# Hybrid decoder layer on 8 cores: order of the first phase, place of the sample tile of v, bank of the scan's states

## The diff under test

The first phase takes the xbc units in another order: blocks 0 to 7 of the first and then of the second quarter, then blocks 8 to 11 of both, then the third and fourth quarter as before. Tables say behind which unit each row tile is normed and turned, and where the units of z and the rows of dt stand. A fourth row buffer is added; the weights of xbc 4 and 5, of z 0 and 1 and the constants are loaded later, and four more row tiles are asked for ahead of the small constants. In the second phase the small matmuls on dt stand some units later. In the scan state(n) writes to bank 4, which front uses too, and the third phase puts one unit of other work between front(n+1) and state(n). In v the sample tile comes thirteenth of 17, and what waited for the sample tile waits for other tiles. Left out below: the loops over the v tiles, which go by V_TILES on every engine, with their buffers by place in that list, and the last lines on the fourth row buffer.

```diff
@@ -173,7 +173,7 @@
     C0 = 16 * 1056
-    xt = [mixf[:, C0 + i * 1024:C0 + (i + 1) * 1024] for i in range(3)]
+    xt = [mixf[:, C0 + i * 1024:C0 + (i + 1) * 1024] for i in range(3)] + [view(common, 1024)]
     xsb = [mix[:, (C0 + 3072 + i * 512) * 2:(C0 + 3072 + i * 512) * 2 + 1024] for i in range(2)]
@@ -267,7 +267,7 @@
         if kind == "v":
-            return P.at("v", 16, n // 2)
+            return P.at("v", 15, n // 2)
         if kind == "xbc":
@@ -302,6 +302,21 @@
+    UNITS = [(c, q) for lo, hi in ((0, 8), (8, 12)) for q in range(2) for c in range(lo, hi)] + [(c, q) for q in (2, 3) for c in range(12)]
+    MEAN_AT = {t: t - 4 if t < 8 else 12 * (t // 4 - 1) + (0, 2, 4, 5)[t % 4] for t in range(4, 19)}
+    TURN_AT = {t: MEAN_AT[t] + 3 for t in range(4, 19)}
+    Z_AT = {18: (0, 0), 20: (1, 0), 22: (0, 1), 24: (1, 1), 31: (0, 2), 34: (1, 2), 41: (0, 3), 44: (1, 3)}
+    DT_AT = {(20, 24, 32, 40)[t // 4] + t % 4: t for t in range(16)}
+    def tiles_at(table, u):
+        return [t for t in sorted(table) if table[t] == u]
+    V_TILES = list(range(12)) + [16] + list(range(12, 16))
     def width(i):
@@ -309,15 +324,12 @@
         units += [("q", c, q) for c in range(4) for q in range(5)]
-        return spread(units, range(16))
-
-    def spread(units, steps):
-        parts = [(p, n) for n in steps for p in ("front", "state", "out")]
         seq, done = [], 0
-        for k, part in enumerate(parts):
-            upto = len(units) * (k + 1) // len(parts)
-            seq.append(part)
-            seq += units[done:upto]
+        for n in range(16):
+            seq += [("front", n)] + units[done:done + 1] + [("state", n)]
+            upto = max(done + 1, len(units) * (n + 1) // 16)
+            seq += units[done + 1:upto] + [("out", n)]
             done = upto
@@ -415,9 +427,9 @@
             src = x_p[t * 128:(t + 1) * 128, :] if t < 16 else x_s if t == 16 else mem[(t - 17) * 128:(t - 16) * 128, :]
-            if t >= 3:
-                sp.wait_ge(*D.at("norm", t - 3, "scaled"))
-            e.dma_start(out=xt[t % 3][:width(t), :], in_=src).then_inc(*H.mark("x%d" % (t % 3), t))
+            if t >= 4:
+                sp.wait_ge(*D.at("norm", t - 4, "scaled"))
+            e.dma_start(out=xt[t % 4][:width(t), :], in_=src).then_inc(*H.mark("x%d" % (t % 4), t))
@@ -425,7 +437,8 @@
             e.dma_start(out=dst, in_=src).then_inc(*H.mark("filter"))
-        rows(3)
+        for t in range(3, 7):
+            rows(t)
         for dst, src in ((hv[:, 0:16], dt_bias.partition_broadcast(128)), (hv[:, 16:32], a_log.partition_broadcast(128)),
@@ -433,7 +446,7 @@
             e.dma_start(out=dst, in_=src).then_inc(*H.mark("consts"))
-        for t in range(4, 19):
+        for t in range(7, 19):
             rows(t)
@@ -569,14 +582,13 @@
             root("norm", t, 4 * (t % 3))
-            if t == 1:
-                load("xbc", 2)
-                load("xbc", 3)
+            if t in (1, 2):
+                load("xbc", t + 1)
+            if t in (5, 6):
+                load("xbc", t - 1)
+            if t == 7:
+                load("z", 0)
                 consts()
-            if t == 3:
-                load("xbc", 4)
-                load("xbc", 5)
-                load("z", 0)
                 load("z", 1)
@@ -730,17 +742,16 @@
                 filter_columns()
-        for q in range(4):
-            for c in range(12):
-                project("xbc", c, q, SEVEN)
-                if c in (5, 7, 9, 11) and 4 * q + 4 + (c - 5) // 2 <= 18:
-                    rows_to_columns(4 * q + 4 + (c - 5) // 2)
-                if (c, q) == (8, 0):
-                    other_columns()
-            for c in range(2):
-                project("z", c, q, SEVEN)
-            for t in range(4 * q, 4 * q + 4):
-                dt_rows(t)
+        for u, (c, q) in enumerate(UNITS):
+            project("xbc", c, q, SEVEN)
+            for t in tiles_at(TURN_AT, u):
+                rows_to_columns(t)
+            if u == 8:
+                other_columns()
+            if u in Z_AT:
+                project("z", *Z_AT[u], SEVEN)
+            if u in DT_AT:
+                dt_rows(DT_AT[u])
         dt_rows(16)
@@ -785,11 +796,11 @@
                 project("z", c, q, SEVEN)
-                if (c, q) == (2, 1):
+                if (c, q) == (2, 4):
                     cumulated()
-                if (c, q) == (3, 0):
+                if (c, q) == (3, 3):
                     split_rows()
-                if (c, q) == (3, 2):
+                if (c, q) == (4, 1):
                     conv_tails()
@@ -823,7 +834,7 @@
             pe.wait_ge(*D.at("ssd", n, "xdtE"))
-            b = take((7,), ("psn", n), (D, ("ssd", n, "hT")))
+            b = take((4,), ("psn", n), (D, ("ssd", n, "hT")))
             e.matmul(bank(b), xsbm[n % 2][:, 512:640], xdtE[n % 2][:, :], start=True, stop=True).then_inc(*P.mark("ssd", n, "psn"))
@@ -1283,33 +1294,29 @@
-        mean(0)
         for t in range(4):
-            if t < 3:
-                mean(t + 1)
+            mean(t)
             norm(t)
         dv.wait_ge(*P.at("setup", "cw"))
         e.tensor_copy(cwc[:, :, 0:5], bank(ps.of("cw"))[:, 0:96].rearrange("p (c k) -> p c k", k=8)[:, :, 0:5]).then_inc(*D.mark("setup", "cw"))
         older = None
-        for q in range(4):
-            for c in range(12):
-                u = q * 12 + c
-                dv.wait_ge(*D.at("setup", "cw"))
-                dv.wait_ge(*A.at("conv", c, q, "begun"))
-                two = tap(c, q, u, 2, "step")
-                if older:
-                    dv.wait_ge(*older[3])
-                    tap(*older[0:3], 0, "conv", older[0], older[1], "acc")
-                dv.wait_ge(*two)
-                older = (c, q, u, tap(c, q, u, 1, "step"))
-                if c in (0, 2, 4, 6) and 4 * q + 4 + c // 2 <= 18:
-                    mean(4 * q + 4 + c // 2)
-                if c in (1, 3, 5, 7) and 4 * q + 4 + c // 2 <= 18:
-                    norm(4 * q + 4 + c // 2)
-                if (c, q) == (8, 0):
-                    other_columns()
-                if (c, q) == (8, 1):
-                    skips()
+        for u, (c, q) in enumerate(UNITS):
+            dv.wait_ge(*D.at("setup", "cw"))
+            dv.wait_ge(*A.at("conv", c, q, "begun"))
+            two = tap(c, q, u, 2, "step")
+            if older:
+                dv.wait_ge(*older[3])
+                tap(*older[0:3], 0, "conv", older[0], older[1], "acc")
+            dv.wait_ge(*two)
+            older = (c, q, u, tap(c, q, u, 1, "step"))
+            for t in tiles_at(MEAN_AT, u - 1):
+                norm(t)
+            for t in tiles_at(MEAN_AT, u):
+                mean(t)
+            if u == 8:
+                other_columns()
+            if u == 20:
+                skips()
         dv.wait_ge(*older[3])
@@ -1814,7 +1823,7 @@
             elif kind == "u":
-                ac.wait_ge(*D.at("v", 16, "gv"))
+                ac.wait_ge(*D.at("v", 15, "bf"))
                 ac.wait_ge(*O.at("gv"))
@@ -1824,20 +1833,16 @@
-        for q in range(4):
-            for c in range(12):
-                u = q * 12 + c
-                if c in (0, 2, 4, 6) and 4 * q + 4 + c // 2 <= 18:
-                    squares(4 * q + 4 + c // 2)
-                begin(c, q)
-                if u >= 3:
-                    convolved((u - 3) % 12, (u - 3) // 12)
-                if c in (6, 8, 10) and 4 * q + 4 + (c - 6) // 2 <= 18:
-                    to_columns(4 * q + 4 + (c - 6) // 2)
-            if q < 3:
-                to_columns(4 * q + 7)
-            for c in range(2):
-                evacuate("z", c, q)
+        for u, (c, q) in enumerate(UNITS):
+            begin(c, q)
+            for t in tiles_at(MEAN_AT, u):
+                squares(t)
+            if u >= 3:
+                convolved(*UNITS[u - 3])
+            for t in tiles_at(TURN_AT, u - 1):
+                to_columns(t)
+            if u - 1 in Z_AT:
+                evacuate("z", *Z_AT[u - 1])
         for c in range(9, 12):
@@ -1852,20 +1857,20 @@
                 evacuate("z", c, q)
-                if (c, q) == (2, 0):
+                if (c, q) == (2, 1):
                     ac.wait_ge(*D.at("dt", "abs"))
                     e.activation(tmpA, tmpA, AF.Exp, scale=-1.0).then_inc(*A.mark("step"))
                     after()
                     e.activation(tmpA, tmpA, AF.Ln, bias=1.0).then_inc(*A.mark("dt", "ln1p"))
                     ac.wait_ge(*D.at("dt", "floor"))
                     e.activation(tk[1], tmpB, AF.Ln).then_inc(*A.mark("dt", "lnd"))
-                if (c, q) == (2, 3):
+                if (c, q) == (3, 1):
                     ac.wait_ge(*P.at("dt", "aend"))
                     ac.wait_ge(*D.at("dt", "wl"))
                     e.activation(tk[3], bank(ps.of("aend"))[:, 0:272], AF.Exp).then_inc(*A.mark("dt", "dec"))
                     ac.wait_ge(*D.at("dt", "wl"))
```

(70 more changed lines are left out.)

## The program it belongs to

```python
hn = rmsnorm(x, norm_g)
gm_uv, gm_gate, ssm_z, ssm_xbc, ssm_dt, mem_q, mem_gate = split(hn @ w_in)     # w_in: 1024 x 7696
# A: u, v = split(gelu(gm_uv)); v = layernorm(v); a_out = u * (W_s v + b) * silu(gm_gate)
xbc = silu(causal_conv(ssm_xbc, width 4))                                       # 1536 channels
dt = softplus(ssm_dt + dt_bias); a = -exp(a_log)
# B: scan in chunks of 128 positions, 16 heads of 64, 2 groups, state 128
#    h = h * exp(acum_end) + B^T (to_end * x * dt);  y = y_diag + C h_prev * exp(acum)
y = (y + d_skip * x) * silu(ssm_z);  b_out = grouped_rmsnorm(y) * ssm_norm_g
# C: c_out = softmax(q K^T / 16) V * silu(mem_gate), K and V from 256 memory tokens
y = x + concat(a_out, b_out, c_out) @ w_out;  final rmsnorm for prompt and sample rows
# outputs too: scan and conv states, K and V, and v of the sample rows (gmlp_v_sample)
```

## The kernel as it stood

| | before |
|---|---|
| median of 3 runs | 1107.0 us (1104.24 to 1107.97) |
| profiled execution, its own time | 1113.1 us |
| its span, slowest core | 1111.6 us (cores 1096.9 to 1111.6) |
| granted TensorE clock, the 8 cores | 0.924 to 0.940 |
| TensorE matmul busy | 932.2 us (84%) |
| VectorE, ScalarE busy | 569.3 us (51%), 532.2 us (48%) |
| chain that ended last | PE 53%, DMA 13%, DVE 11%, ACT 10%, issue 9% |

### One profiled run, no edit

One profiled execution on the slowest core, in us unless ns is written; L12 is line 12 of the kernel. 1 busy time (PEld: TensorE's weight loads), 2 busy tenths in 40 slices (PEclk: granted clock), 3 DMA queues, 4 the chain that ended last, 5 costly groups with the idle time before them and its releaser, 6 DMA issues.

```text
span 1111.6 us, 18583 instructions; the slowest of 8 cores (1096.9 to 1111.6 us)
## 1 busy us (share of the span) xinstructions
PE 932.2 (84%) x6589; PEld 490.4 (44%) x6696; DVE 569.3 (51%) x968; ACT 532.2 (48%) x876; POOL 150.9 (14%) x177
## 2 busy tenths in 40 slices
PE   1798997978898778988776799699998599897997
PEld 1344454455454334444443344355555245453543
DVE  3589995146565444545557576254336233342342
ACT  3477775365465565756566523255554032322211
POOL 5000010001001000000000023211012023323300
PEclk9989998988999689998887799899999899998999
DMA  9931208229410110303010102876456969999842
GB/s 177 183 81 58 68 1 95 31 44 149 56 20 4 17 20 1 38 2 38 1 20 1 39 20 38 104 99 82 69 82 104 194 157 224 219 211 240 223 124 67
DMA packets 99671, 94.52 MB, mean 85 GB/s; under 512 B 6002, under 2 KB 80018, under 8 KB 99580
## 3 DMA queue, kind: packets, MB, share of 16 engines
q0 software_dynamic: 52928, 43.10, 30.7%
q1 hardware_dynamic: 46652, 50.22, 15.3%
HBM read 116.16 MB, written 20.24 MB: 123 GB/s over the span
## 4 chain that ended last, share of the span: by engine, by line
PE 53%; DMA 13%; DVE 11%; ACT 10%; issue 9%; SPq 1%; POOL 1%; DVEq 0%; ACTq 0%; POOLq 0%
PE pp L715 23%; PE pp L1085 9%; PE pp L983 5%; DMA hn<-w_out 4%; DMA o_ssm_s<-ar 3%; DVE mix L1283 3%; DMA mix<-x_p 3%; PE pp L842 2%; DMA ar<-st_ssm 2%; PE pp L838 2%; ACT ar L1942 1%; DMA o_ssm_s<-hn 1%; ACT ar L1890 1%; PE pp L1009 1%; PE pp L916 1%
## 5 line engine op out<-in xcount | busy, mean ns | idle before, releaser
L715 PE MATMUL pp<-hn,ring 128*128 128x512 bf16 (+1 forms) x1710 | 354.0, 358 | 16.9 <-ACT mix L1815 7.8
L715 PEld LDWEIGHTS pp<-hn,ring 128*128 128x128 bf16 x1760 | 154.2, 100 | 187.4 <-issue 38.5
L1283 DVE SCALAR_TENSOR_TENSOR mix<-pp,ar,mix 128x509 f32<-128x509 f32 (+1 forms) x144 | 97.5, 742 | 20.3 <-ACT mix L1759 19.9
L1085 PE MATMUL pp<-hn,mix 128*128 128x512 bf16 (+1 forms) x413 | 96.0, 382 | 0.4
L566 POOL TENSOR_TENSOR ar<-ar 128x1 f32<-128x1 f32 (+1 forms) x53 | 39.7, 750 | 383.6 <-DVE ar L1623 145.8
L1616 DVE TENSOR_TENSOR ar<-pp,ar 128x512 f32<-128x512 f32 (+1 forms) x34 | 23.2, 690 | 123.0 <-PE pp L1085 112.5
L1085 PE MATMUL pp<-ring,mix 128*128 128x512 bf16 (+1 forms) x281 | 70.7, 395 | 2.3 <-DVE ar L1616 0.8
L559 POOL DMA_DIRECT2D ring<-w_in x27 | 24.4, 908 | 325.5 <-PE pp L715 248.8
L1085 PEld LDWEIGHTS pp<-hn,mix 128*128 128x128 bf16 (+1 forms) x420 | 41.8, 100 | 50.5 <-issue 2.2
L983 PE MATMUL pp<-ring,hn 128*128 128x512 bf16 (+1 forms) x272 | 59.9, 380 | 0.5 <-ACT mix L1964 0.5
L2036 ACT ACTIVATE hn<-ar 128x1024 bf16<-128x1024 f32 (+1 forms) x17 | 17.9, 1055 | 68.1 <-DVE ar L1616 68.0
(11 more groups left out here) (303 smaller groups left out, 1632.4 us busy)
## 6 DMA issues: line engine op xcount, KB each, us to landing
ring<-w_in POOLq DMA_DIRECT2D x27, 512.0 KB, 9.7
mix<-x_p SPq DMA_DIRECT2D x16, 512.0 KB, 6.8
ar<-ck POOLq DMA_DIRECT2D x16, 512.0 KB, 6.9
ar<-x_p SPq DMA_DIRECT2D x16, 512.0 KB, 8.7
ar<-cv POOLq DMA_DIRECT2D x16, 512.0 KB, 9.9
y_p<-ar SPq DMA_DIRECT2D x16, 512.0 KB, 5.6
ar<-st_ssm SPq DMA_DIRECT2D x27, 256.0 KB, 6.5
o_ssm_s<-ar SPq DMA_DIRECT2D x27, 256.0 KB, 7.6
```

Of the source, the lines that this page charges most:

```text
L715: ins = e.matmul(bank(b)[:, 0:n], w[:, k, (c % 2) * 128:(c % 2) * 128 + 128], hnT[:, k, lo:lo + n], start=k == 0, stop=k == 7)
L1085: ins = e.matmul(bank(b)[:L], mixT[:, k, i * 128:i * 128 + L], wout(k)[:, half * 512:(half + 1) * 512], start=k == 0, stop=k == 23)
L1283: e.scalar_tensor_tensor(to, row[:, 0:509 + kk] if q == 0 else row[:, kk:kk + 509], cwc[:, c, 1 + kk:2 + kk], to, ALU.mult, ALU.add).then_ ...
```

## On the chip

The edit saved 3.2% of the run time.

The changed kernel takes 1075.25 us (median of 4 runs, 1071.14 to 1155.15) against 1107.49 us before (4 runs): 32 us less by the medians. The slowest of the four runs is a disturbed one and is left out of the ratio, which is 0.9682 (95% interval 0.965 to 0.9713), that is 3.2% or 35 us at 1107.5 us. The prediction was 1076 us.

The account below looks back on a forecast made before the run. Three stretches were each limited by something else, with VectorE the limit from the first tap; gains of 14, 4, 7 and 10 us made 35, less about 4 for the clock, 31 us: 1076 us, range 1062 to 1093.

Parts of the forecast that it names:

- the first two phases 18: From the kernel's start to the scan: 14 us from the first phase and 4 us from projections, dt rows and dt matmuls.
- The scan, 7 us forecast: Scan: TensorE's 16.8 us wait for the state's addition goes, partly landing in the exponentials' 25.7 us; 7 of 42 us gained.
- The clock, 4 us taken back: TensorE stands denser after the change, its granted clock was 0.77 in one scan stretch; about 4 us subtracted from the gain.
- The first phase, 14 us forecast: First phase: first tap at about 29 us, 10 us earlier, VectorE the limit from there, turned-rows wait mostly gone; 14 us.
- The 14.5 us wait for the turned rows: First phase: TensorE's 14.5 us wait for turned rows would be mostly gone, counted within the 14 us gain.
- The second phase, 4 us forecast: Projections and dt rows among VectorE-bound units shorten TensorE's tail; later dt matmuls take most of their 4.3 us wait; 4 us.
- The end of v, 10 us forecast: End of v: sample rows stored long before as thirteenth tile, ending u's 15.03 us idle and TensorE's 10.9 us; 10 us.
- The risk that was named: Scan: state held back by next front's copies, 32 steps at 2 us lose 64 us, some 1140 us; slower 0.03.

## Looking back

### Why the prediction was right in sum, and where it was wrong

The main cause of the measured gain is the scan. The gain is 32 us by the medians and 35 us by the ratio; with the scan's two edits put back alone, and all else as changed, 24 of the 35 us were gone (ratio 0.9898 against 0.9682). The stretch from the scan's first front to the start of v fell by 26.0 us (400.4 to 374.4), of which 18.9 in the first group. The prediction gave the scan 7 us, the first two phases 18, the end of v 10, and took 4 back for the clock: 31 us. By the starts of marked instructions, as means over the cores of one execution each, it was 26, 7 and 8, with the clock in those figures and nothing taken back. That the total fit is luck: a gain taken too small and a gain taken too large cancelled, and the sign of the clock's term was wrong. The three stretches come to 41 us, more than the gain in time, because the time is that of the slowest core: the slowest cores of the two profiled executions differ by 37 us, and of these the execution before was the slowest of its four (1113.17 us, the others 1104.24 to 1107.97).

- **The scan, 7 us forecast, 26 measured.** The mechanism of the bank was as said: out(n) waited 16.8 us for the state's addition and waits no more, and state(n) now waits 11.0 us for the copy out of the bank that it shares with front. The term was too small even for the bank: with the bank's edit alone the scan was 12.5 us shorter than with neither (386.8 against 399.3). What the sum left out is the unit placed behind every front in the first group. A projection takes 1.89 us there and the exponential that lift waits for 1.03 us, so TensorE works through it; that edit alone made the scan 17.3 us shorter (382.0). The row of the 25.7 us of waits for the exponentials, now 9.1, had been read, and then only as the place where the new wait would land. With the bank put back alone the first group kept 16.2 of its 18.9 us; with the placement put back alone it kept 9.7. The two overlap.
- **The clock, 4 us taken back, and the sign was wrong.** The forecast said that a denser TensorE would get a lower clock. The time at half clock (1.2 GHz) fell from 154.6 to 110.2 us per core, in the scan's first group from 22.2 to 7.3 us; with the scan put back it was 19.2 us there. It went down together with the waits. On the cores whose traces have all matmuls, TensorE's busy time for the same matmuls fell by 15 us (939.2 to 924.0), of which 7.8 in the first group (106.9 to 99.1), beside 11.0 us less of idle time there. The Trainium skill, "TensorE: Matmul & The Clock Gate", section "HAM oscillation — how this bites in real kernels", tells of a kernel that waits for a DMA after every burst of matmuls and begins every next burst at the low clock, and it counts the penalty as half of the time at that clock. The penalty agrees in the first group, 7.8 us for 14.8 us less at half clock. The waits here were for ScalarE and VectorE and shorter: but for one of 3.2 to 3.4 us near the group's start none was over 1.6 us in the kernel before.
- **The first phase, 14 us forecast, about nothing by the last tap.** The first tap came 10.5 us earlier, as forecast, and the last at 162.0 us instead of 162.6. The step that failed is that VectorE would be the limit from the first tap on. Up to 60 us it is not: the 16 DMA engines are full in both kernels (share 1.06 and 1.05), TensorE waits 7.6 us for weights and ScalarE 6.3 us for a row tile, and VectorE has done hardly more by 60 us than before (31.8 us against 30.3 over the 8 cores). Without the loads of three of the weight blocks the last tap came 5.1 us earlier. From 60 to 165 us the units of z and the rows of dt among the taps cost another part: with them behind the taps the last tap came 5.8 us earlier. The Trainium skill, "Trainium Kernel Development and Optimization", section "Key Constraints", says that DMAs issued from several engines' queues run on the same 16 engines and interleave; the trace agrees: with four row tiles asked for ahead of the small constants, where one stood before, the third weight block landed 26.6 us after it was asked for instead of 17.1 us, and TensorE waited for it until 40.6 us.
- **A row misread.** The 14.5 us wait for the turned rows was counted as a wait within the phase. It is TensorE's idle time from the kernel's start to its first transposes, and it became 11.1 us. The row as a whole did not fall: 24.5 us before, 25.7 us after.
- **The second phase, 4 us forecast.** The first front came 7.2 us earlier, of which 0.6 us was there at the last tap. The wait that the later dt matmuls were to remove fell from 4.3 to 2.7 us, less than forecast. The place of z and dt counts for more: with all of them behind the taps the first front came at 225.7 us, 7.3 us later than changed. The kernel before had them between the quarters, which was not put back alone, so how the gain divides between that and the dt matmuls stays open. With the first two phases wholly as before the first front came 6.8 us later than changed and the kernel took 10.5 us more (2 to 19 by the intervals), against the 18 us forecast for them.
- **The end of v, 10 us forecast.** From the last v matmul to the first sample scores 9.4 us less (19.3 to 9.9), for the reason given: TensorE's wait there fell from 10.9 to 1.7 us. v itself took 1.6 us more (67.7 us; it took 66.3 us in the two experiments whose records show only 0.3 us at half clock there). This part was not tried alone; in every run with the sample tile thirteenth the stretch was 9.9 us.
- **The risk that was named did not come.** The state, held back by the next front's copies, was to delay every one of 32 steps by 2 us. It waited 8 times, 11.0 us in all and 2.8 us at the longest.

### What to carry to other kernels

Here a short piece of independent TensorE work did most right behind the matmul whose result another engine must first process; the length of that engine's instruction (1.03 us) says what it has to cover. An earlier start of one engine is worth only what the loads behind it can feed: compare the work done by a fixed time, not the time of the first instruction. Moving a buffer out of a shared PSUM bank trades one wait for another; name the new partner's wait before counting the gain.

### What the runs showed of the hardware

Idle time of TensorE costs more than itself here. In the first group of the scan, with the same 891 matmuls, 17.2 us of idle time stood beside 22.2 us at 1.2 GHz, and 6.2 us beside 7.4 us; with both edits of the scan put back it was 17.7 us beside 18.8 us (means of the six cores with all matmuls). What the low level costs shows in one projection of eight matmuls: 3.57 us at a granted clock of 0.50 (at 40.62 us in the changed kernel), 1.89 us at 1.00 (at 287.27 us). All eight cores working, the records of all eight profiled executions show only the levels 1.0 and 0.5.

In the first 60 us of the changed kernel GpSimd's queue, which loads the weights and changes their type from f32 to bf16, moved 3.9 MB in 8726 packets, whose time is put at 61% of the 16 DMA engines' span; SyncE's queue, which loads the row tiles, moved 7.9 MB in 3258 packets for 43%. Per byte written the weights' queue took nearly three times as much of what both share. With three of its loads left out VectorE was 4.4 us further on by 60 us (36.2 against 31.8).

Two windows of the kernel before show what TensorE did where the clock was low:

```profile
165.00:180.00 15.00, 10.62 (x64) 5.41 (x62) 5.73 (x15) 9.41 (x17) 4.27 (x5) 0.78 0.95 96
225.00:240.00 15.00, 9.06 (x72) 5.91 (x71) 4.66 (x9) 9.38 (x14) 0.88 (x1) 0.77 0.29 36
```

Both are changes of phase in which TensorE was busy for 10.6 and 9.1 of 15 us, and the mean clock of each is under 0.8.
